# Decoder block: an opening of four weight blocks instead of three, with one partial sum kept between strips

## Chip, core and metric

One Trainium2 chip, one of its cores. The number is the device time of one execution in microseconds (us), the median of several runs. Inputs lie in HBM and the result goes back to HBM inside the measured time.

## What is computed

One layer of a decoder trunk with 256 tokens of width 2048, all in float32. It has three sub-layers: a SwiGLU feed-forward of hidden width 5504, a token mixer, and a second feed-forward. Each is wrapped in an RMS norm before and after and in a shift, a scale and a gate that come from a conditioning vector `c` through one 2048 x 18432 matrix.

```python
def rms_norm(x, g):
    y = x * lax.rsqrt(jnp.mean(x * x, axis=-1, keepdims=True) + EPS)
    return y * g

def swiglu(h, w_in, w_out):
    gate, up = jnp.split(h @ w_in, 2, axis=-1)
    return (jax.nn.silu(gate) * up) @ w_out

def sandwich(x, fn, g_pre, g_post, shift, scale, gate, res_w):
    h = rms_norm(x, g_pre) * (1.0 + scale[:, None]) + shift[:, None]
    y = rms_norm(fn(h), g_post)
    return x + res_w * gate[:, None] * y

def reference(x, c, ada_w, ada_b, norm_g, ffn1_w_in, ffn1_w_out, ...):
    mod = jax.nn.silu(c) @ ada_w[l] + ada_b[l]
    sh1, sc1, gt1, sh2, sc2, gt2, sh3, sc3, gt3 = jnp.split(mod, N_MOD, axis=-1)
    x = sandwich(x, lambda h: swiglu(h, ffn1_w_in[l], ffn1_w_out[l]), ..., sh1, sc1, gt1, 0.5)
    x = sandwich(x, lambda h: token_mixer(h, ...), ..., sh2, sc2, gt2, 1.0)
    x = sandwich(x, lambda h: swiglu(h, ffn2_w_in[l], ffn2_w_out[l]), ..., sh3, sc3, gt3, 0.5)
```

## The kernel before

**The unit of work.** Every large product runs in three passes of a reduced float32 type. ScalarE (ACT) copies a raw weight piece of 128 x 1024 to `w_hi` (rounded), VectorE (DVE) subtracts it from the raw piece to give `w_lo`, and TensorE (PE) adds up hi x hi, hi x lo and lo x hi. One such piece is a *unit*: one ACT copy, one DVE subtraction, 12 matmuls of 512 columns (2 token tiles x 2 chunks x 3 passes). `w_hi` and `w_lo` have four buffers, `w_raw` has four slots of two units. The semaphores `hi_done`, `lo_done` and `pe_used` count units on ACT, DVE and PE. Every engine works down its own list in the order of the code; there is no scheduler, so the order is written out by hand.

**The groups.** Eight units (16 chunks of 128 input rows, 512 output columns) are a group. The first feed-forward is groups 0, 1, 2, ... in turn: a gate block into the PSUM tile `ps_g`, an up block into `ps_u`, then an output group into `ps_y` and `ps_t`. `hidden(j, g, width)` is one such set of three groups, for hidden block j.

**The opening.** Before a unit can be multiplied, its two chunks of x need their shift and scale, which are columns of `mod`. These come from 2 x 2048 x 2048 values of `ada_w` (33.6 MB). The kernel therefore walks the 16 chunks in *strips* (`STRIP_CHUNKS`: 4, 4, 4, 2 and 2 chunks). For each strip DVE multiplies tiles of `ada_w` of 1 MB each (`first_tile` loads them, `first_ada` multiplies them by `cond` and adds them up in an even and an odd accumulator, in `acc` and `odd`); PE adds up the 128 partitions with one-column matmuls against `ones` (`first_sums`, 4 per chunk); DVE turns the sums into `modcol` (`first_columns`); ACT applies them (`first_xt_hi`) and DVE makes the low part (`first_xt_lo`). While PE works on the units of strip s, DVE and the DMA queues work on the tiles of strip s + 1. The opening holds three blocks (groups 0, 1, 2: gate 0 in `ps_g`, up 0 in `ps_u`, gate 1 in `ps_t`), so a strip of 4 chunks has 6 units; the fourth block of the hidden pair (up 1, group 3) follows after the opening as a plain group. `first_sums(s + 1)` stands ahead of the last unit of strip s, and `warm(n, ps)` puts n filler matmuls of 128 columns ahead of it.

**Later tiles.** The other seven ninths of `ada_w` (112 tiles of 1 MB, loaded on GpSimd's queue by `load_ada`) are multiplied on DVE between the units (`ada_unit`). `UNIT_FFN1` is the list of units, counted from the end of the opening, at which one of the 96 tiles of the first feed-forward is due: every 12/5 units. `MODS_LATER` gives their order and their place in `acc`. The sums over partitions of four of these vectors are made by PE transposes and DVE reductions during hidden blocks `ROWS_AT` (`turned_half`, `column_sums`). For hidden blocks 1, 3, 5, 7 (`on_vector`) DVE also transposes the hidden block (`turn_hidden`).

## Time and profile before

| | us |
|---|---|
| median of 3 runs | 1898.13 (1897.89 to 1899.44) |
| the profiled execution | 1899.21 |
| its span | 1897.4 |
| PE busy in the span | 1854.0 (98%) |
| DVE busy | 1495.9 (79%) |
| ACT busy | 856.9 (45%) |
| HBM read | 483.31 MB, 256 GB/s over the span |

The profiled execution is 1.1 us above the median, and 1.8 us of it lie outside the span. PE's share of busy time contains filler matmuls and matmuls at half clock, so it isn't all useful work. Matmul lengths in the rows are those of one instruction with its pipeline; what a matmul costs in a row of them is the distance between starts.

### The profile page before, as it was taken

To read this page: it belongs to the slowest core of one execution; us is meant where nothing else is said; L and a number is where in the kernel's file an instruction comes from. 1 tells how busy PE (TensorE), PEld (TensorE's weight loads), DVE (VectorE), ACT (ScalarE), POOL (GpSimd) and SP (SyncE) were. 2 spreads that over 40 slices of the span, in tenths; PEclk is the share of its full clock that TensorE was granted. 3 is DMA by queue.
4 is the path that set the end of the run, shared out by engine and by line. 5 is a ranking of instruction groups with operands and counts; after the bars stand their busy time and mean duration, and the time that the engine had idled before them with its cause. 6 is when DMAs were issued, how large, how long until landed. Compare 5 with 4: busy or idle time off the path is not lost.

```text
span 1897.4 us, 21957 instructions
## 1 busy us (share of the span) xinstructions
PE 1854.0 (98%) x8743; PEld 1545.2 (81%) x8743; DVE 1495.9 (79%) x1633; ACT 856.9 (45%) x1095; POOL 82.0 (4%) x151
## 2 busy tenths in 40 slices
PE   6999999999999999999999999999999999999997
PEld 6878888888888889877778887888888888888895
DVE  5989989999989989975876587677777785676576
ACT  4244443443443444574666446544444434443443
POOL 0001000000000000010000010000000000000000
PEclk9999999999999999999999999999999999999998
DMA  9999999999998999655444454666776655556552
GB/s 369 369 372 360 341 363 332 353 342 346 356 347 316 389 342 343 246 161 181 149 134 134 162 176 167 231 233 237 250 249 234 240 191 198 189 198 213 175 199 78
DMA packets 208677, 486.84 MB, mean 257 GB/s; under 512 B 8560, under 2 KB 29760, under 8 KB 193472
## 3 DMA queue, kind: packets, MB, share of 16 engines
q1 hardware_dynamic: 191648, 365.72, 55.9%
q0 software_dynamic: 16224, 117.47, 16.5%
q10 hardware_dynamic: 704, 2.25, 0.3%
q8 instruction: 69, 1.13, 0.2%
q14 instruction: 32, 0.26, 0.0%
HBM read 483.31 MB, written 2.10 MB: 256 GB/s over the span
## 4 chain that ended last, share of the span: by engine, by line
PE 83%; DVE 10%; DMA 2%; issue 2%; ACT 1%; SPq 1%; ACTq 0%; DVEq 0%; POOL 0%
PE ps_u L1557 10%; PE ps_u L1559 10%; PE ps_u L1558 10%; PE ps_g L1557 8%; PE ps_g L1559 8%; PE ps_g L1558 8%; PE ps_y L1558 4%; PE ps_y L1559 4%; PE ps_y L1557 4%; PE ps_t L1557 4%; PE ps_t L1559 4%; PE ps_t L1558 4%; DVE w_lo L983 3%; DVE arena L1017 2%; DVE arena L1273 1%
## 5 line engine op out<-in xcount | busy, mean ns | idle before, releaser
L601 ACT ACTIVATE w_hi<-w_raw 128x1024 fp32r<-128x1024 f32 (+2 forms) x604 | 628.5, 1042 | 873.3 <-PE ps_u L1559 303.7
L983 DVE TENSOR_TENSOR w_lo<-w_raw,w_hi 128x1024 fp32r<-128x1024 f32 (+2 forms) x604 | 717.8, 1198 | 313.2 <-ACT w_hi L601 310.9
L1557 PE MATMUL ps_u<-w_hi,xT_hi 128*128 128x512 f32 (+2 forms) x880 | 342.6, 389 | 3.7 <-DVE w_lo L1286 1.4
L1559 PE MATMUL ps_u<-w_hi,xT_lo 128*128 128x512 f32 (+2 forms) x880 | 338.5, 385 | 0.0
L1558 PE MATMUL ps_u<-w_lo,xT_hi 128*128 128x512 f32 (+2 forms) x880 | 338.4, 385 | 0.0
L1557 PE MATMUL ps_g<-w_hi,xT_hi 128*128 128x512 f32 (+1 forms) x816 | 319.0, 391 | 0.7 <-DVE w_lo L983 0.4
L1559 PE MATMUL ps_g<-w_hi,xT_lo 128*128 128x512 f32 (+1 forms) x816 | 314.5, 385 | 0.0
L1558 PE MATMUL ps_g<-w_lo,xT_hi 128*128 128x512 f32 (+1 forms) x816 | 314.2, 385 | 0.0
L1017 DVE SCALAR_TENSOR_TENSOR arena<-ada_raw,cond,arena 128x2048 f32<-128x2048 f32 x108 | 253.3, 2345 | 5.8 <-DMA ada_raw<-in_ada_w 5.7
L1557 PEld LDWEIGHTS ps_u<-w_hi,xT_hi 128*128 128x128 f32 x880 | 165.2, 188 | 37.3 <-issue 3.1
L1559 PEld LDWEIGHTS ps_u<-w_hi,xT_lo 128*128 128x128 f32 x880 | 165.2, 188 | 31.8
L1558 PEld LDWEIGHTS ps_u<-w_lo,xT_hi 128*128 128x128 f32 x880 | 165.3, 188 | 30.3
L1557 PEld LDWEIGHTS ps_g<-w_hi,xT_hi 128*128 128x128 f32 x816 | 153.2, 188 | 34.3 <-DVE w_lo L983 4.0
L1559 PEld LDWEIGHTS ps_g<-w_hi,xT_lo 128*128 128x128 f32 x816 | 153.1, 188 | 29.9
L1558 PEld LDWEIGHTS ps_g<-w_lo,xT_hi 128*128 128x128 f32 x816 | 153.3, 188 | 28.4
L1557 PE MATMUL ps_y<-w_hi,hT_hi 128*128 128x512 f32 x320 | 124.7, 390 | 0.0
L1559 PE MATMUL ps_y<-w_hi,hT_lo 128*128 128x512 f32 x320 | 124.5, 389 | 0.0
L1558 PE MATMUL ps_y<-w_lo,hT_hi 128*128 128x512 f32 x320 | 124.5, 389 | 0.0
L1559 PE MATMUL ps_t<-w_hi,hT_lo 128*128 128x512 f32 x320 | 124.5, 389 | 0.0
L1557 PE MATMUL ps_t<-w_hi,hT_hi 128*128 128x512 f32 x320 | 124.5, 389 | 0.0
L1558 PE MATMUL ps_t<-w_lo,hT_hi 128*128 128x512 f32 x320 | 124.5, 389 | 0.0
L541 POOL DMA_DIRECT2D ada_raw<-in_ada_w x112 | 60.5, 540 | 992.8 <-DVE arena L1017 861.8
(323 smaller groups left out, 1900.0 us busy)
## 6 DMA issues: line engine op xcount, KB each, us to landing
w_raw<-in_ffn_w_in SPq DMA_DIRECT2D x157, 1024.0 KB, 6.2
ada_raw<-in_ada_w POOLq DMA_DIRECT2D x112, 1024.0 KB, 7.1
w_raw<-in_ffn_w_out SPq DMA_DIRECT2D x80, 1024.0 KB, 6.7
w_raw<-in_mix_w_in SPq DMA_DIRECT2D x32, 1024.0 KB, 5.1
ada_raw<-in_ada_w SPq DMA_DIRECT2D x32, 512.0 KB, 9.1
arena<-in_ada_w SPq DMA_DIRECT2D x32, 512.0 KB, 9.6
w_raw<-in_mix_w_out SPq DMA_DIRECT2D x16, 1024.0 KB, 5.0
w_raw<-in_ffn_w_in SPq DMA_DIRECT2D x16, 768.0 KB, 6.1
```

The source lines that it names most:

```text
L541: pool.dma_start(ada_raw[:, a % 2, :], ada_v[k, :, mod * D:(mod + 1) * D]).then_inc(ada_later[a % 2], 16)
L601: nc.scalar.activation(w_hi[:, u % 4, 0:n, 0:width], w_raw[:, s, 2 * hf:2 * hf + n, 0:width], ACT.Copy).then_inc(hi_done, 3 if g in EARLY_ ...
L983: nc.vector.tensor_tensor(w_lo[:, u % 4, 0:n, 0:width], w_raw[:, s, 2 * hf:2 * hf + n, 0:width], w_hi[:, u % 4, 0:n, 0:width].bitcast(F32) ...
L1017: ins = nc.vector.scalar_tensor_tensor(acc[:, pos, :], ada_raw[:, a % 2, :], cond[:, k:k + 1], acc[:, pos, :], ALU.mult, ALU.add)
L1273: ins = nc.vector.scalar_tensor_tensor(part, raw, weight, part, ALU.mult, ALU.add)
L1557: nc.tensor.matmul(o, a_hi[:, k, rows], w_hi[:, b, c, 0:width], start=start, stop=False)
L1558: nc.tensor.matmul(o, a_hi[:, k, rows], w_lo[:, b, c, 0:width], start=False, stop=False)
L1559: ins = nc.tensor.matmul(o, a_lo[:, k, rows], w_hi[:, b, c, 0:width], start=False, stop=stop)
```

## The change

The opening now holds four blocks, the fourth being up 1 (`DFF + NB`), and walks four strips of 4 chunks each. A strip has 8 units. PSUM has room for three blocks beside the column sums, so the fourth (called `KEPT`) is built in `ps_y`, copied by ACT to `partial` (128 x 1024 in `acc`) after the first four units of a strip (`save_partial`), and put back by two float32 matmuls with the identity at the start of the next strip (`take_partial`); in the last strip it is put back into `ps_u`, after the product of the first hidden block has been read from there. PE waits for `modcol_done` at the start of each later strip, and for `partial_saved` ahead of the fillers. The fillers ahead of the column sums are 14 in each strip, where there were 24, 24, 0 and, elsewhere in the fourth strip, 12. ACT makes the first product of strips 1 to 3 (`first_products`) where DVE did. Group 3 is no longer run after the opening. The later tiles of `ada_w` are due every 11/5 units from the end of the opening (unit 32, before unit 24), the first column sums in hidden block 4 instead of 3, and GpSimd's two `start_acc` stand among its loads instead of ahead of them.

```diff
-ROWS_AT = (3, 5, 7, 9)
+ROWS_AT = (4, 5, 7, 9)
...
-STRIP_CHUNKS = ((0, 4), (4, 4), (8, 4), (12, 2), (14, 2))
+STRIP_CHUNKS = ((0, 4), (4, 4), (8, 4), (12, 4))
...
-OPENING = 3
+OPENING = 4
+KEPT = 3
+BLOCK_COLS = (0, DFF, NB, DFF + NB)
+STRIP_UNITS = 2 * OPENING
...
-UNIT_FFN1 = [12 * a // 5 for a in range(6 * KD)]
+UNIT_FFN1 = [11 * a // 5 for a in range(6 * KD)]
...
+def block_of(s, i):
+
+    return (0, 3, 1, 2)[i] if s < STRIPS - 1 else i
...
             for s in range(STRIPS):
                 more = s + 1 < STRIPS
+                first_weights(s, 0)
                 if more:
                     first_tile(s + 1, 0)
...
+                first_weights(s, 1)
                 if more:
                     first_tile(s + 1, 1)
-                first_weights(s, 1)
                 first_weights(s, 2)
-                for i in range(2, STRIP_TILES[s + 1] if more else 0):
+                if more:
+                    first_tile(s + 1, 2)
+                first_weights(s, 3)
+                for i in range(3, STRIP_TILES[s + 1] if more else 0):
                     first_tile(s + 1, i)
...
+            def save_partial(s):
+
+                act.wait_ge(pe_used, STRIP_UNITS * s + 4)
+                nc.scalar.activation(partial, ps_y[:, :, :], ACT.Copy).then_inc(partial_saved, 1)
+
+            def first_products(s):
+
+                act.wait_ge(ada_landed[0], 32 * ((first_count(s, 0) - 1) // 4) + 32)
+                act.wait_ge(ada_done, first_count(s, 0) - 1)
+                need(act, cols_done, s - 1)
+                raw = first_slots[0].rearrange("p (m k n) -> p m k n", m=2, k=2)
+                for k in range(2):
+                    ins = nc.scalar.activation((even, odd)[k][:, s % 2, :, :], raw[:, :, k, :], ACT.Copy, scale=cond[:, k:k + 1])
+                ins.then_inc(ada_done, 1)
...
+            def take_partial(ps):
+
+                for t in range(TILES):
+                    nc.tensor.matmul(ps[:, t, :], ident[:, :], partial[:, t, :], start=True, stop=False)
+
...
             for s in range(STRIPS):
-                start, units = first_units(s)
-                for i in range(units):
-                    if s == STRIPS - 2 and i == 1:
-                        warm(12, ps_y)
-                    if i == units - 1 and s + 1 < STRIPS:
-                        warm((24, 24, 0, 0)[s], ps_y)
+                last = s == STRIPS - 1
+                if s:
+                    pe.wait_ge(modcol_done, s + 1)
+                if s and not last:
+                    take_partial(ps_y)
+                for i in range(STRIP_UNITS):
+                    v, (q, hf) = STRIP_UNITS * s + i, divmod(i, 2)
+                    b, pair = block_of(s, q), 2 * s + hf
+                    ps = (ps_g, ps_u, ps_t, ps_u if last else ps_y)[b]
+                    if last and b == KEPT and hf == 0:
+                        transpose_h(0, 4, 0, ps_g)
+                        take_partial(ps_u)
+                    if i == STRIP_UNITS - 1 and not last:
+                        pe.wait_ge(partial_saved, s + 1)
+                        warm(14, ps_y)
                         first_sums(s + 1)
```

DVE's order from the column sums of strip 1 to the next strip's products, before. Names: `w_lo` is a unit's low part, `bias1` and `modcol` are the columns, `xT_lo` the low part of two chunks of x, `arena<-...cond` a product of a tile of `ada_w`:

```order
L1286 TENSOR_TENSOR w_lo<-w_raw,w_hi 128x1024 x2
L1294 TENSOR_TENSOR bias1<-ps_y,bias1 128x2x4
L1295 COPY modcol<-bias1 128x4
L1296 SCALAR_TENSOR_TENSOR modcol<-bias1,gpre 128x4
L1302 TENSOR_TENSOR xT_lo<-arena,xT_hi 128x512
L1273 SCALAR_TENSOR_TENSOR arena<-ada_raw,cond,arena 128x2x512
L1273 SCALAR_TENSOR_TENSOR arena<-ada_raw,cond,arena 128x1024
L1286 TENSOR_TENSOR w_lo<-w_raw,w_hi 128x1024
L1302 TENSOR_TENSOR xT_lo<-arena,xT_hi 128x512
L1286 TENSOR_TENSOR w_lo<-w_raw,w_hi 128x1024
L1273 SCALAR_TENSOR_TENSOR arena<-arena,cond 128x2x512
```

The same place after:

```order
L1285 TENSOR_TENSOR w_lo<-w_raw,w_hi 128x1024 x2
L1293 TENSOR_TENSOR bias1<-ps_y,bias1 128x2x4
L1294 COPY modcol<-bias1 128x4
L1295 SCALAR_TENSOR_TENSOR modcol<-bias1,gpre 128x4
L1301 TENSOR_TENSOR xT_lo<-arena,xT_hi 128x512
L1285 TENSOR_TENSOR w_lo<-w_raw,w_hi 128x1024
L1301 TENSOR_TENSOR xT_lo<-arena,xT_hi 128x512
L1272 SCALAR_TENSOR_TENSOR arena<-ada_raw,cond,arena 128x1024 x2
L1285 TENSOR_TENSOR w_lo<-w_raw,w_hi 128x1024 x2
L1272 SCALAR_TENSOR_TENSOR arena<-arena,cond 128x1024 x2
L1285 TENSOR_TENSOR w_lo<-w_raw,w_hi 128x1024
L1272 SCALAR_TENSOR_TENSOR arena<-arena,cond 128x1024 x2
```

The single product ahead of the columns is gone from DVE; both `xT_lo` now stand ahead of the next product, and two low parts follow it instead of one.

ACT's order from the last units of strip 0 into strip 1, before:

```order
L781 ACTIVATE w_hi<-w_raw 128x1024 x5
L695 ACTIVATE arena<-arena,modcol 128x256 x2
L698 ACTIVATE xT_hi<-arena 128x512
L781 ACTIVATE w_hi<-w_raw 128x1024
L695 ACTIVATE arena<-arena,modcol 128x256 x2
L698 ACTIVATE xT_hi<-arena 128x512
```

And after, from the first two units of strip 1:

```order
L758 ACTIVATE w_hi<-w_raw 128x1024 x2
L674 ACTIVATE arena<-arena,modcol 128x256 x2
L677 ACTIVATE xT_hi<-arena 128x512
L758 ACTIVATE w_hi<-w_raw 128x1024
L674 ACTIVATE arena<-arena,modcol 128x256 x2
L677 ACTIVATE xT_hi<-arena 128x512
L772 ACTIVATE arena<-ada_raw,cond 128x1024 x2
L758 ACTIVATE w_hi<-w_raw 128x1024 x5
L763 ACTIVATE arena<-ps_y 128x1024
```

Two products of a tile (`arena<-ada_raw,cond`) stand behind the second `xT_hi` and ahead of the strip's other units, and the copy of the kept block (`arena<-ps_y`) behind them.

## Rows read from the trace of the kernel before

**Rows 1.** Page, busy tenths in 40 slices of 47.4 us.
```profile
PE   6999999999999999999999999999999999999997
```
**Rows 2.** Stretches, PE alone: length, PE busy (instructions), granted clock, DMA share, GB/s.
```profile
39.60:49.80 10.20, 7.80 (x25) 0.50 1.05 387
...
70.40:76.90 6.50, 6.50 (x18) 0.50 1.05 388
...
100.90:104.40 3.50, 3.50 (x9) 0.52 1.06 387
...
147.70:170.50 22.80, 22.79 (x104) 1.00 0.94 334
```
**Rows 3.** Stretches, all engines: length; PE, PEld, DVE, ACT, POOL busy; clock, DMA, GB/s.
```profile
66.96:97.03 30.07, 28.77 (x152) 24.94 (x152) 26.75 (x28) 9.58 (x12) 0.00 (x0) 0.89 1.06 384
38.47:141.40 102.93, 96.91 (x504) 82.85 (x504) 89.89 (x109) 36.69 (x47) 3.55 (x4) 0.90 1.05 372
170.00:235.30 65.30, 65.25 (x287) 53.40 (x287) 64.63 (x57) 27.24 (x26) 5.30 (x10) 1.00 0.95 352
235.30:300.70 65.40, 65.40 (x302) 54.49 (x301) 56.57 (x43) 26.26 (x25) 5.30 (x10) 1.00 0.97 357
```
**Rows 4.** Timeline of PE: start, length, line, out<-in, shape, count [idle before].
```profile
44.58 0.77 PE L1790 MATMUL ps_g<-w_hi,xT_hi 128*128 128x512 f32 x1 [2.40 <-ACT xT_hi L698]
...
52.58 0.39 PE L1557 MATMUL ps_u<-w_hi,xT_hi 128*128 128x512 f32 x1
...
60.74 5.52 PE L1655 MATMUL ps_y<-ident 128*128 128x128 f32 x48
67.10 0.38 PE L1780 MATMUL ps_y<-ones,arena 128*128 128x1 f32 x2 [0.84 <-DVE arena L1273]
...
71.06 0.77 PE L1557 MATMUL ps_t<-w_hi,xT_hi 128*128 128x512 f32 x1
...
76.32 0.63 PE L1790 MATMUL ps_g<-w_hi,xT_hi 128*128 128x512 f32 x1
...
156.01 1.04 PE L1621 MATMUL ps_t<-ident,arena 128*128 128x128 f32 x8
...
170.50 0.39 PE L1557 MATMUL ps_y<-w_hi,hT_hi 128*128 128x512 f32 x1
```
**Rows 5.** Timeline of DVE in the second strip.
```profile
66.96 1.41 DVE L1270 TENSOR_SCALAR arena<-ada_raw,cond 128x1024 f32<-128x1024 f32 x2
...
71.29 0.16 DVE L1294 TENSOR_TENSOR bias<-ps_y,bias 128x8 f32<-128x8 f32 x1
...
73.53 0.69 DVE L1302 TENSOR_TENSOR xT_lo<-arena,xT_hi 128x512 fp32r<-128x512 f32 x1 [1.82 <-ACT xT_hi L698]
...
85.19 1.22 DVE L1286 TENSOR_TENSOR w_lo<-w_raw,w_hi 128x1024 fp32r<-128x1024 f32 x1
86.33 4.86 DVE L1273 SCALAR_TENSOR_TENSOR arena<-ada_raw,cond,arena 128x1024 f32<-128x1024 f32 x4
```
**Rows 6.** Timeline of ACT at the same place.
```profile
67.92 2.00 ACT L781 ACTIVATE w_hi<-w_raw 128x1024 fp32r<-128x1024 f32 x2 [14.07 <-DMA w_raw<-in_ffn_w_in]
71.75 1.09 ACT L695 ACTIVATE arena<-arena,modcol 128x256 f32<-128x256 f32 x2 [1.83 <-DVE modcol L1296]
72.87 0.63 ACT L698 ACTIVATE xT_hi<-arena 128x512 fp32r<-128x512 f32 x1
```
**Rows 7.** Timeline of PE in the mixer: float32 matmuls of 256 and 128 columns.
```profile
1031.86 0.59 PE L1910 MATMUL ps_y<-ada_raw,arena 128*128 128x256 f32 x2
1032.29 0.59 PE L1901 MATMUL ps_y<-ada_raw 128*128 128x256 f32 x2
```
**Rows 8.** Timeline of DVE, then of PE, where a hidden block is turned.
```profile
207.41 1.23 DVE L983 TENSOR_TENSOR w_lo<-w_raw,w_hi 128x1024 fp32r<-128x1024 f32 x1
...
208.36 0.39 PE L1559 MATMUL ps_g<-w_hi,xT_lo 128*128 128x512 f32 x1
208.69 0.50 PE L1557 MATMUL ps_g<-w_hi,xT_hi 128*128 128x512 f32 x1
```

More of the change, by code:

```diff
@@ L231, in build @@
         w_landed = [sem(f"w_landed{s}") for s in range(4)]
-        half_landed = [sem(f"half_landed{i}") for i in range(2 * OPENING)]
         ada_landed = [sem(f"ada_landed{s}") for s in range(4)]
@@ L783, in _ @@
             for s in range(STRIPS):
-                start, units = first_units(s)
+                start = STRIP_UNITS * s
                 first_hi(start)
-                if s >= STRIPS - 2:
-                    first_xt_hi(STRIP_CHUNKS[s][0] // 2)
-                    first_hi(start + 1)
-                    first_hi(start + 2)
-                    continue
-                for i in range(1, units):
-                    first_hi(start + i)
-                    if 2 * i - 2 < STRIP_CHUNKS[s][1]:
-                        first_xt_hi(STRIP_CHUNKS[s][0] // 2 + i - 1)
@@ L795, in _ @@
-            act.wait_ge(pe_used, 7 * OPENING + 1)
-            nc.scalar.activation(silu[:, :, :], ps_g[:, :, :], ACT.Silu).then_inc(silu_done, 1)
+                first_hi(start + 1)
+                first_xt_hi(2 * s)
+                first_hi(start + 2)
+                first_xt_hi(2 * s + 1)
+                if s + 1 < STRIPS:
+                    first_products(s + 1)
+                for i in range(3, 6):
+                    first_hi(start + i)
+                if s < STRIPS - 1:
+                    first_hi(start + 6)
+                    first_hi(start + 7)
+                    save_partial(s)
@@ L1031, in y_add, with h_mul @@
                 return f
-            def h_mul(j, g, width, used=None):
+            def h_mul(j, g, width, used=None, ps=ps_u):
                 def f():
@@ L1265, in first_ada @@
                 for k in range(depth):
-                    part = (acc[:, 1:3, chunk:chunk + width], odd[:, s % 2, :, 0:width])[k % 2]
+                    part = (even, odd)[k % 2][:, s % 2, :, 0:width]
                     raw = first_slots[i % 4].rearrange("p (m k n) -> p m k n", m=2, k=depth)[:, :, k, :]
@@ L1339, in _ @@
                 first_columns(s)
-                first_xt_lo(first_xt)
-                if tiles:
-                    first_ada(s + 1, 1)
-                    done = 2
-                for i in range(2, units):
-                    first_lo(start + i)
-                    if 2 * i - 2 < STRIP_CHUNKS[s][1]:
-                        first_xt_lo(first_xt + i - 1)
-                    late = i - units // 2 + 1
-                    upto = 2 + (tiles - 2) * late // (units - units // 2) if tiles and late > 0 else done
-                    for t in range(done, upto):
-                        first_ada(s + 1, t)
-                    done = upto
+                if more:
+                    sums_at[0] = sums_at[1] = (ada_done, first_count(s + 1, 0))
+                first_xt_lo(2 * s)
+                first_lo(start + 2)
+                first_xt_lo(2 * s + 1)
+                if more:
+                    first_ada(s + 1, 1)
+                first_lo(start + 3)
+                first_lo(start + 4)
+                if not more:
+                    first_lo(start + 5)
+                    first_lo(start + 6)
+                    h_mul(0, 0, NB, start + 4)()
+                    first_lo(start + 7)
+                    continue
+                first_ada(s + 1, 2)
+                first_lo(start + 5)
+                first_ada(s + 1, 3)
+                first_lo(start + 6)
+                first_ada(s + 1, 4)
+                first_lo(start + 7)
+                for i in range(5, STRIP_TILES[s + 1]):
+                    first_ada(s + 1, i)
             ffn_dve(0)
@@ L1817, in _ @@
                     pe.wait_ge(xt_lo_done, pair + 1)
-                    unit(xT_hi, xT_lo, 2 * pair, v % 4, 2, NB, lambda t: ps[:, t, :], pair == 0, pair == KD // 2 - 1).then_inc(pe_used, 1)
+                    unit(xT_hi, xT_lo, 2 * pair, v % 4, 2, NB, lambda t: ps[:, t, :], v // STRIP_UNITS == 0 and hf == 0,
+                         pair == KD // 2 - 1 if b < KEPT else hf == 1).then_inc(pe_used, 1)
             ffn_pe(0)
```

124 lines of the change are left out of this document (36 added, 88 removed).

## Prediction

> **What bounds the kernel now.** I read the page's slices first: PE is at nine tenths or more in all slices but the first and the last [rows 1]. A change to the opening can therefore give only what the opening loses. Next the stretches, to see what that is. In the second strip PE is busy 28.8 of 30.07 us, but its clock is 0.89 on the mean, DVE is busy 26.75 us and the DMA engines move 384 GB/s, against 388 at best [rows 2, 3]. So three resources are close to full there, and part of PE's time is fillers. The timeline of PE gives the landmark for the whole sum: the first output group (unit 32) starts at 170.50 us [rows 4], both before and after the change with exactly 32 units behind it. From there to the end the work is the same in both, so what the landmark moves, the end moves.
>
> A unit costs PE 2.72 us at full clock (52.58 to 60.74 us is three units) and 5.26 us at half (71.06 to 76.32) [rows 4]. Two stretches show 0.50 for 10.2 and 6.5 us, one 0.52 for 3.5 us, 1.2 GHz instead of 2.4 GHz [rows 2]. Each follows column sums: those of strip 1 run from 67.10 to 71.06 us [rows 4], 32 instructions that use the array little.
>
> **What is removed and added on PE.** Fillers: 72 before and 54 after in and ahead of the sums (12 of them ahead of the first in both), at 5.52/24 = 0.23 us each [rows 4]: 4.1 us less. The return of the kept block: six float32 matmuls of 512 columns. None of this width stands in the trace. The nearest is one of 256 columns, 0.43 us from start to start [rows 7]; 0.43 is the lower bound (no growth with width) and 1.7 the upper (half clock), and I take twice the row, 0.86 each, since a 256-column one is half the work: 1.7 us per return, 5.2 us in all. Eight transposes (1.04 us by their row [rows 4], of which I count 0.8, since the last one's pipeline overlaps the next matmul) and all 32 units stay. So PE's list gets 1.1 us longer; what can be won is idle time and clock.
>
> **DMA.** A strip now loads 8 tiles and 4 weight pieces, 12.58 MB, before 11.5. At 388 GB/s [rows 2] that is 32.4 us, before 29.7, and the measured 30.07 is close to that.
>
> **DVE's chain, the new limit.** Let E be the moment when PE goes on after the sums (71.06 us in strip 1). Columns start at 71.29, ACT's shift and scale at 71.75, `xT_lo` at 73.53 [rows 5, 6]. On ACT then follow in order: the next unit's copy (2.00/2 = 1.0), the second `xT_hi` (1.75, from 71.75 to 73.50), and the new products, two activations of 1024 that I price by the copy at 1.0 each [rows 6]; their bounds are 0.5 and 1.5, from the smaller activations and with an extra wait for a tile. DVE's first product of the strip waits for them: E + 2.4 + 1.0 + 1.75 + 2.0 = E + 7.1. From there DVE has 7 tiles of 2.4 us (4.86 us for two) and 5 low parts of 1.14 (85.19 to 86.33) [rows 5], 22.5 us, till the strip's last tile, on which the next sums wait. That makes E + 29.5, and with 3.6 us of sums at full clock (16 groups of four instructions) a period of 33.1 us, where 30.07 stood. The product taken off DVE is the cheap one, 1.41 us [rows 5], and it now waits behind ACT's other work.
>
> PE's own path in this period: one unit 2.7, the return 1.7, seven units 19.1, 14 fillers 3.2, together 26.7 us. It has 2.8 us of slack, so a stretch at half clock after the sums is paid there with idle time, except in the last strip. `partial_saved` ends while PE is in the strip's fifth or sixth unit, so it costs nothing; if ACT were 8 us late it would. `modcol_done` ends 0.7 us after E, under unit 7 of the strip.
>
> **The sum.** The first sums end at about 42.0 us, as now (PE then waits 2.40 us for `xT_hi`, till 44.58 [rows 4]). DVE's chain gives the second sums at 42.0 + 29.5 = 71.5 us, before 67.10; PE is there at 52.58 + 5 x 2.72 + 3.2 = 69.4 and idles 2.1 us. Third sums: 71.5 + 33.1 = 104.6. Fourth: 137.7, ending at 141.3. Then one unit (2.7), eight units (21.8), a return (1.7) and the transposes (0.8): 168.3 us. That is the floor, 2.2 us ahead of 170.50.
>
> The clock comes on top. In three of the five sums now it falls, and where it falls inside them the rest takes twice as long: each sums 0 to 1.8 us more, I take 0.9, three times 2.7 us on the chain. After the last sums PE has no slack, and the loss is 1.7 us (a 3.5 us stretch) to 3.3 (6.5 us) [rows 2]; I take 2.4. Landmark 168.3 + 2.7 + 2.4 = 173.4, or +2.9 us.
>
> Here the fillers matter. Before, the sums of strip 1 followed 5.5 us of fillers and 0.84 us of idle time; after, 3.2 us of fillers and 2.1 us of idle time, so fewer matmuls stand ahead of the array's quiet time. The Trainium skill, "TensorE: Matmul & The Clock Gate", section "HAM oscillation — how this bites in real kernels", says that a wait between bursts makes the gate throttle again, so that the next burst starts cold. The trace agrees on the second burst (0.50 from 70.40 us), and by that rule every sums here would end in a slow stretch, the case of the second rival below; a kernel with its clock up through the sums would stay at the floor.
>
> **After the opening.** A tile every 11/5 units instead of 12/5 is 10.9 instead of 10 in 24 units, 2.1 us more of DVE in 65.3 us. DVE is busy 64.6 us in the stretch from 170 us and 56.6 in the next [rows 3]: it alternates, because it transposes every other hidden block. In the full one PE already waits: DVE's low part from 207.41 us ends when PE needs it, and the start at 208.69 comes 0.33 us after the one before instead of 0.23 [rows 8]. In the new order I count the same place 0.6 us later, and the one after it too: +0.7 us. The column sums of block 4 fall on such a block (two reductions, 2.4 us of DVE), but PE's own sixteen transposes there, at up to 1.04 us for eight [rows 4], give most of it back. DMA demand rises by one tile in 65 us, to 368 GB/s at 352 now [rows 3], under the 388 it can do. The tiles end 11 units sooner, which lightens the last hidden block: -0.5 us, an estimate, since DVE's waits there are of that size. GpSimd's two `start_acc` stand in a gap of 5 to 8 us between loads. Net +0.2.
>
> **The total.** 1899.2 (the profiled execution) + 2.9 + 0.2 = 1902.3; against the median of 1898.1, which lies 1.1 lower, 1901.2. I say 1901.
>
> **Rivals.** (1) The clock stays up through the sums. The longer busy stretch of a strip (eight units instead of six) speaks for it. Against it: the sums stay 3.6 us long and fillers got fewer. Landmark 168.3, +0.2 later: 1896.1. (2) The clock falls in each of the three sums early and stays low for 6.5 us, as in the first strip (10.2 us at 0.50 [rows 2]). 3 x 1.8 on the sums, 3.3 at the end, and 0.6 twice where the slack of 2.8 us doesn't cover the loss: 168.3 + 9.9 = 178.2, +7.7, so 1906. It decides as soon as the stretch covers more than half of two sums. (3) DVE or DMA gives out later: at 97% and 11/5, each of the four transposed blocks could cost PE 1 to 2 us instead of 0.3, and in the opening 12 pieces a strip could get only 372 GB/s (the mean of the opening [rows 3]), 33.8 us and 0.7 us more per strip. Together +4 on the forecast: 1905. (4) DVE's chain isn't the limit, because ACT's products come sooner and slots fill earlier; then PE's path counts: second sums at 69.4, a period of 26.7 + 3.6 = 30.3, landmark 161 to 164, and 1890. Against it: the seven tiles and eight low parts alone are 26 us, and E waits for sums that wait for them.
>
> **Chances.** Forecast 0.54 (1899 to 1904; a fifth of it beyond 0.2%), rival 1 0.13, rival 2 0.17, rival 3 0.13, rival 4 0.03. A measurement of this kernel can tell about 0.2%, or 3.8 us, from no change. Faster by more: 0.04 (rival 4 and a corner of rival 1). Slower by more: 0.11 + 0.15 + 0.11 = 0.37. The rest, 0.59, is within 0.2%. The range reaches from just above rival 1, 1897, to rival 2, 1906.
>
> **What would show it.** In the profile after: sums starting near 71.5, 105 and 138 us (a period of 33, DVE's last tile ending just ahead of each); ACT's products ending 7 us after each sums; PE idle 2 us before the second sums and under 3 before the others; two float32 matmuls of 512 columns taking 1.7 us; a landmark near 173 us; clock stretches of 0.50 right after each sums; and PE's waits for `w_lo` near unit 46. I'm wrong if the period is below 31 us (then the chain was mis-ordered), if a landmark below 169 us shows (then the clock held), or if the landmark is right and the end isn't (then the ada tiles' pace after the opening decides).

## The result and the profile after

The kernel after took **1909.28 us** (median of six runs, 1906.49 to 1910.10), where the kernel before took 1898.41 us beside it. The ratio is 1.0055, with a 95% interval of 1.0043 to 1.0066: slower by 10.9 us. The prediction was 1901.0 us with a range of 1897 to 1906, so the time lies above its range, and the forecast that it would stay within 0.2% of the kernel before was wrong as well.

The profiled execution took 1910.09 us, its span 1908.3 us, against 1897.4 before. The landmark (the first output group, unit 32) stands at 177.58 us, where it stood at 170.50 us [rows 4]. So 7.1 us were lost up to the landmark and 3.8 us behind it (1730.7 us from the landmark to the span's end, before 1726.9). These two sums are what is to be explained.

The page's slices of the kernel after, in slices of 47.7 us. PE is as full as in [rows 1]; only the granted clock is lower in the second and third slice (8 tenths), where the page of before has 9:

```profile
PE   6999999999999999999999999999999999999997
...
PEclk9889999999999999999999999999999999999999
```

Stretches of PE in the kernel after, to be set beside [rows 2]: length, PE busy (instructions), granted clock, DMA share, GB/s. The first is the first column sums; then each later column sums and the stretch behind it. A window that holds 33 instructions reaches a little beyond the 32 of the sums, so a length in the text is taken from the timeline: from the start of the first sums row to the start of the matmul behind the last.

```profile
37.51:41.00 3.49, 3.49 (x34) 1.00 1.06 387
70.77:77.61 6.84, 6.84 (x32) 0.50 1.05 385
77.61:82.00 4.39, 4.39 (x14) 0.66 1.05 387
107.40:113.80 6.40, 6.40 (x33) 0.54 1.05 387
113.80:120.00 6.20, 6.20 (x18) 0.65 1.05 387
143.50:148.70 5.20, 5.17 (x33) 0.69 1.05 408
148.70:155.00 6.30, 6.30 (x22) 0.72 0.95 372
```

The timeline of PE around the three later column sums and at the landmark. Sixteen rows of this kind make one column sums; the first two and the matmul behind the last are shown:

```profile
64.07 3.29 PE L1643 MATMUL ps_y<-ident 128*128 128x128 f32 x28
70.77 0.59 PE L1761 MATMUL ps_y<-ones,arena 128*128 128x1 f32 x2 [3.41 <-DVE arena L1272]
71.22 0.56 PE L1762 MATMUL ps_y<-ones,arena 128*128 128x1 f32 x2
...
77.61 0.77 PE L1545 MATMUL ps_t<-w_hi,xT_hi 128*128 128x512 f32 x1
...
107.38 0.38 PE L1761 MATMUL ps_y<-ones,arena 128*128 128x1 f32 x2 [1.48 <-DVE arena L1272]
...
113.77 0.77 PE L1545 MATMUL ps_t<-w_hi,xT_hi 128*128 128x512 f32 x1
...
143.53 0.38 PE L1761 MATMUL ps_y<-ones,arena 128*128 128x1 f32 x2 [0.81 <-DVE arena L1272]
...
148.65 0.77 PE L1545 MATMUL ps_t<-w_hi,xT_hi 128*128 128x512 f32 x1
...
177.58 0.39 PE L1545 MATMUL ps_y<-w_hi,hT_hi 128*128 128x512 f32 x1
```

The reader is to see three things. The 28 instructions of the 14 fillers are followed by 3.41 us in which PE waits for DVE's last tile. Two sums instructions then start every 0.43 us instead of every 0.22 us (1.2 GHz, granted clock 0.50, instead of 2.4 GHz), so the first of the three later column sums take 6.84 us, the next 6.39 and the last 5.12, where those from 67.10 us before took 3.96 us [rows 4]. Only the first of the three are slow from their first row on: the second fall to half clock at their third row (107.84 us) and the third at their ninth (145.34 us). And from the end of one column sums to the start of the next it is 29.8 us both times (77.61 to 107.38, 113.77 to 143.53).

DVE in the same strip, the answer to [rows 5]:

```profile
77.79 0.17 DVE L1293 TENSOR_TENSOR bias<-ps_y,bias 128x8 f32<-128x8 f32 x1 [4.81 <-PE ps_y L1762]
...
80.04 0.69 DVE L1301 TENSOR_TENSOR xT_lo<-arena,xT_hi 128x512 fp32r<-128x512 f32 x1 [1.82 <-ACT xT_hi L677]
...
84.81 2.48 DVE L1272 SCALAR_TENSOR_TENSOR arena<-ada_raw,cond,arena 128x1024 f32<-128x1024 f32 x2 [1.48 <-ACT arena L772]
...
102.45 4.87 DVE L1272 SCALAR_TENSOR_TENSOR arena<-arena,cond 128x1024 f32<-128x1024 f32 x4
```

ACT ahead of it, the answer to [rows 6]:

```profile
79.92 1.04 ACT L758 ACTIVATE w_hi<-w_raw 128x1024 fp32r<-128x1024 f32 x1
80.87 1.08 ACT L674 ACTIVATE arena<-arena,modcol 128x256 f32<-128x256 f32 x2
81.98 0.63 ACT L677 ACTIVATE xT_hi<-arena 128x512 fp32r<-128x512 f32 x1
82.51 2.18 ACT L772 ACTIVATE arena<-ada_raw,cond 128x1024 f32<-128x1024 f32 x2
```

DVE stands still 4.81 us for the sums, of which 3.2 us are their half clock (6.84 for 3.6 us), and waits 1.48 us more for ACT's products, which stand behind the copy of a weight piece and the second `xT_hi`.

Behind the landmark the timeline of PE shows its waits for DVE's low parts, the answer to [rows 8]. These are all rows up to 760 us with such a wait; the kernel before has one there, of 0.64 us at 755.82 us:

```profile
216.12 0.50 PE L1545 MATMUL ps_g<-w_hi,xT_hi 128*128 128x512 f32 x1 [0.30 <-DVE w_lo L983]
...
222.70 0.47 PE L1545 MATMUL ps_u<-w_hi,xT_hi 128*128 128x512 f32 x1 [0.43 <-DVE w_lo L983]
...
353.40 0.50 PE L1545 MATMUL ps_g<-w_hi,xT_hi 128*128 128x512 f32 x1 [0.77 <-DVE w_lo L983]
...
623.31 0.50 PE L1545 MATMUL ps_g<-w_hi,xT_hi 128*128 128x512 f32 x1 [1.88 <-DVE w_lo L983]
...
749.12 0.44 PE L1545 MATMUL ps_g<-w_hi,xT_hi 128*128 128x384 f32 x1 [0.87 <-DVE w_lo L983]
```

They make 4.25 us (4.7 us from the landmark to the end, where before has 1.0). The first four fall in or right behind the units in which DVE transposes the hidden blocks 1 (units 44 to 46), 3 and 7, the last near the end of the first feed-forward. The loss is complete there: from the landmark to the matmul that waits 0.20 us for DVE, at 807.97 us here and at 797.12 us before, it is 630.39 against 626.62 us, 3.8 us more.

### The profile page after: what moved, and what is told of

It reads as the page before. It is cut to its first block, busy times and chain, and to the rows that moved or that the text cites. A ratio compares the mean times of both kernels' runs of the same rounds, so it can differ in the third digit from the quotient of the medians.

```text
span 1908.3 us, 21898 instructions
## 1 busy us (share of the span) xinstructions
PE 1859.9 (97%) x8719; PEld 1549.5 (81%) x8719; DVE 1489.4 (78%) x1608; ACT 866.1 (45%) x1104; POOL 81.7 (4%) x151
## 4 chain that ended last, share of the span: by engine, by line
PE 80%; DVE 13%; issue 3%; ACT 2%; DMA 1%; ACTq 0%; DVEq 0%; POOL 0%
PE ps_u L1545 9%; PE ps_u L1547 9%; PE ps_u L1546 9%; PE ps_g L1545 8%; PE ps_g L1547 8%; PE ps_g L1546 8%; DVE w_lo L983 4%; PE ps_t L1545 3%; PE ps_t L1546 3%; PE ps_t L1547 3%; PE ps_y L1547 3%; PE ps_y L1545 3%; PE ps_y L1546 3%; DVE arena L1017 3%; DVE arena L1272 2%
## 5 line engine op out<-in xcount | busy, mean ns | idle before, releaser
L586 ACT ACTIVATE w_hi<-w_raw 128x1024 fp32r<-128x1024 f32 (+2 forms) x596 | 620.5, 1042 | 869.4 <-PE ps_u L1547 300.6
L983 DVE TENSOR_TENSOR w_lo<-w_raw,w_hi 128x1024 fp32r<-128x1024 f32 (+2 forms) x596 | 709.7, 1199 | 307.8 <-ACT w_hi L586 305.5
L1545 PE MATMUL ps_u<-w_hi,xT_hi 128*128 128x512 f32 (+2 forms) x856 | 333.4, 389 | 1.2 <-issue 0.8
L1547 PE MATMUL ps_u<-w_hi,xT_lo 128*128 128x512 f32 (+2 forms) x856 | 329.2, 385 | 0.0
L1546 PE MATMUL ps_u<-w_lo,xT_hi 128*128 128x512 f32 (+2 forms) x856 | 329.0, 384 | 0.0
L1545 PEld LDWEIGHTS ps_u<-w_hi,xT_hi 128*128 128x128 f32 x856 | 160.7, 188 | 33.5 <-issue 4.2
L1547 PEld LDWEIGHTS ps_u<-w_hi,xT_lo 128*128 128x128 f32 x856 | 160.6, 188 | 30.9
L1546 PEld LDWEIGHTS ps_u<-w_lo,xT_hi 128*128 128x128 f32 x856 | 160.8, 188 | 29.7 <-issue 0.2
```

The source lines that it names most:

```text
L586: nc.scalar.activation(w_hi[:, u % 4, 0:n, 0:width], w_raw[:, s, 2 * hf:2 * hf + n, 0:width], ACT.Copy).then_inc(hi_done, 3 if g in EARLY_ ...
L983: nc.vector.tensor_tensor(w_lo[:, u % 4, 0:n, 0:width], w_raw[:, s, 2 * hf:2 * hf + n, 0:width], w_hi[:, u % 4, 0:n, 0:width].bitcast(F32) ...
L1545: nc.tensor.matmul(o, a_hi[:, k, rows], w_hi[:, b, c, 0:width], start=start, stop=False)
L1546: nc.tensor.matmul(o, a_hi[:, k, rows], w_lo[:, b, c, 0:width], start=False, stop=False)
L1547: ins = nc.tensor.matmul(o, a_lo[:, k, rows], w_hi[:, b, c, 0:width], start=False, stop=stop)
```

## The experiments

Landmark and rest (from the landmark to the span's end) are read from the one profiled execution of each kernel; times are medians, ratios are to the kernel before in the same comparison. Where an execution's landmark and the median don't say the same, the median counts. Of the single edits to the kernel after, only experiment 3 has an interval clear of the kernel after's own; the medians of 1, 2, 6 and 12 moved by 1.6 to 2.7 us with intervals that overlap it, and what these four show, they show in their profiles.

| kernel | landmark us | rest us | median us | ratio to before (95%) |
|---|---|---|---|---|
| before | 170.50 | 1726.9 | 1898.4 to 1899.3 | |
| after | 177.58 | 1730.7 | 1909.28 | 1.0055 (1.0043 to 1.0066) |
| 1: after, 28 fillers | 175.65 | 1729.7 | 1906.92 | 1.0041 (1.0026 to 1.0056) |
| 2: after, pace 12/5 | 176.87 | 1733.1 | 1911.93 | 1.0066 (1.0049 to 1.0083) |
| 3: after, product on DVE | 171.90 | 1729.6 | 1903.66 | 1.0029 (1.0017 to 1.0040) |
| 4: 1, 2 and 3 together | 174.55 | 1734.5 | 1910.21 | 1.0059 (1.0044 to 1.0074) |
| 5: before, 14 fillers | 174.56 | 1726.0 | 1902.29 | 1.0017 (1.0008 to 1.0027) |
| 6: after, wide sums | 174.85 | 1731.1 | 1907.65 | 1.0044 (1.0029 to 1.0059) |
| 7: 6 and 3 together | 164.46 | 1730.2 | 1897.39 | 0.9992 (0.9983 to 1.0002) |
| 8: 7, pace 23/10 | 164.06 | 1730.6 | 1896.47 | 0.9983 (0.9974 to 0.9993) |
| 9: before, wide sums | 170.93 | 1726.9 | 1899.27 | 0.9999 (0.9990 to 1.0009) |
| 10: 7, first block sums in block 3 | 163.90 | 1729.9 | 1898.58 | 0.9997 (0.9987 to 1.0007) |
| 11: 7, tiles spread | 165.11 | 1726.2 | 1893.33 | 0.9971 (0.9959 to 0.9982) |
| 12: after, tiles spread | 177.11 | 1726.8 | 1907.07 | 1.0039 (1.0026 to 1.0053) |

My theory was that two things cost the opening, the clock in the column sums (fewer fillers, more idle time ahead of them) and ACT's product in DVE's chain, and that the pace of the later tiles costs the rest. The rivals were that only one of the two acts in the opening, and that the rest suffers from the longer opening and not from the pace.

### 1. Twice the fillers

```diff
-                        warm(14, ps_y)
+                        warm((28, 28, 28)[s], ps_y)
```

> The changed kernel with 28 fillers instead of 14 ahead of each of the three later column sums (3.2 us more of filler matmuls each). Theory A (the clock): the three sums take 6.84, 6.4 and 5.1 us in the changed kernel because too little stands ahead of them, and at full clock they take 3.6; they go back to 3.6 to 4.5 us, the units after the sums are still partly slow, and the time falls by 5 to 8 us, to 1901 to 1904. Rival B (DVE's chain alone): the sums' length doesn't matter because the strip's period is set by VectorE and the loads; the time changes by less than 2 us, or rises by up to 2 us since TensorE has 3.2 us more to do per strip.

The timeline of PE shows the sums of strip 2 right behind the fillers, without a wait, and in stretches:

```profile
71.69:75.20 3.51, 3.51 (x33) 1.00 1.05 384
75.20:80.00 4.80, 4.80 (x15) 0.64 1.06 389
```

The column sums take 3.6 us (71.69 to 75.28) instead of 6.84, at 2.4 GHz (granted clock 1.00); the two later ones take 4.2 and 3.5. The clock then falls in the unit behind them (0.64), where the kernel after has it low too (0.66). The fillers are not free: 14 more are 3.2 us on PE's path, which now sets the start of the sums (71.69 instead of 70.77). What is left is 1.9 us at the landmark and 2.4 us in the median. So the fillers that the change took away held the clock, and putting them back is worth little, since PE has to make time for them. The sums came out as theory A said; the time did not, 2.4 us less instead of 5 to 8. More fillers also leave no wait ahead of the sums, so this run can't tell the work of the fillers from the missing wait.

### 2. The pace of before

```diff
-UNIT_FFN1 = [11 * a // 5 for a in range(6 * KD)]
+UNIT_FFN1 = [12 * a // 5 for a in range(6 * KD)]
```

> The changed kernel with the later tiles due every 12/5 units again instead of every 11/5. Theory (VectorE's pace after the opening): TensorE's waits for the low parts, 4.7 us after the opening in the changed kernel against 1.0 us before, fall to 1 to 1.5 us, the opening's landmark (first output group at 177.6 us) stays, and the time falls by 3 to 4 us, to 1905 to 1906. Rival (the waits come from where the column sums and the transposed blocks fall, not from the pace): the time stays within 1 us of 1909.

A miss for both forecasts: 1911.93 us. The rest got longer, 1733.1 instead of 1730.7 us. PE's waits for `w_lo` behind the landmark went from 4.7 down to 2.9 us, but a new wait of 2.4 us, for DVE's `xT_lo`, stands at the end of the first feed-forward: counted from unit 32 instead of 24, the last tile falls on unit 260, in the last output group (from unit 256 on), and DVE makes it (2.34 us from 791.35 us) right ahead of that `xT_lo`. The old pace from the new start is therefore no undo of this part. The experiment didn't settle the rest; experiments 11 and 12 did.

### 3. The first product on DVE again

`first_products` is left out and DVE makes the first product of strips 1 to 3, ahead of its columns:

```diff
-                if s + 1 < STRIPS:
-                    first_products(s + 1)
...
-                first_columns(s)
                 if more:
-                    sums_at[0] = sums_at[1] = (ada_done, first_count(s + 1, 0))
+                    first_ada(s + 1, 0)
+                first_columns(s)
```

> The changed kernel with the first product of strips 1 to 3 back on VectorE, ahead of the column arithmetic, in the time in which VectorE waits for the sums. Theory (the chain through ScalarE): 2.0 us go from each of the three periods, since VectorE's second product no longer waits 7.2 us after the sums for ScalarE's, but 5.2: the sums start near 68.8, 103.5 and 138, the landmark falls by 5 to 6 us, and the time goes to 1903 to 1905, if the clock behaves as in the changed kernel. Rival (loads are the limit: 12 pieces a strip): the period stays within 0.5 us of 36.5 and the time within 1.5 us of 1909.

The landmark came 5.7 us sooner, the median 5.6 us, inside the theory's 1903 to 1905. DVE behind the first of the later sums, which end at 74.04 us:

```profile
79.67 2.48 DVE L1260 SCALAR_TENSOR_TENSOR arena<-ada_raw,cond,arena 128x1024 f32<-128x1024 f32 x2
```

It goes on with its second products 5.6 us after the end of the sums, where the kernel after did 7.2 us after it (77.61 to 84.81). The 1.41 us of the product itself are hidden behind PE's column sums, during which DVE has little else to do. PE's wait ahead of the sums went from 3.41 to 0.44 us, and these sums stayed at full clock (3.6 us). The later two still fell (5.0 and 5.3 us), though PE waited only 0.79 us ahead of each.

### 4. The three together

> The three edits together: 28 fillers, pace 12/5, first product on VectorE. If the three causes add up: minus 6 (clock), minus 3.5 (pace), minus 5 (chain, of which 28 fillers eat some, since TensorE's own path of 26.7 + 3.2 + 3.6 = 33.5 us per strip then sets the period): 1896 to 1899, level with the kernel before. If TensorE's path with 28 fillers binds fully, the gain of the chain is lost and the time is 1899 to 1902.

A miss: 1910.21 us, no better than the kernel after. It carries the 2.4 us of experiment 2 at the end of the first feed-forward (2.8 here), and its landmark, 174.55, is later than with the product alone: with DVE's chain shorter, 28 fillers put PE's own path on the critical one (it waits for nothing ahead of any of the three sums, which take 3.5, 4.3 and 3.5 us). Edits that each repair one limit don't add up when one of them spends the slack that another wins.

### 5. Fewer fillers in the kernel before

```diff
-                        warm((24, 24, 0, 0)[s], ps_y)
+                        warm((14, 14, 0, 0)[s], ps_y)
```

> The kernel before with 14 instead of 24 fillers ahead of the sums of strips 1 and 2 and nothing else changed. Theory (fillers hold the clock through the sums): with 2.3 us of fillers fewer TensorE idles 3.1 us or more ahead of these sums, the sums fall to half clock and take 5 to 6.8 us instead of 3.6 to 4.0, and since here too VectorE's columns wait for them, the landmark at 170.5 us comes 2 to 5 us later: 1900 to 1903. Rival (in three blocks the strip has slack from the loads, so longer sums are absorbed): 1898 to 1899.

This is one part of the change done alone. PE in the kernel with this edit:

```profile
65.77 0.38 PE L1780 MATMUL ps_y<-ones,arena 128*128 128x1 f32 x2 [2.85 <-DVE arena L1273]
66.01 0.56 PE L1781 MATMUL ps_y<-ones,arena 128*128 128x1 f32 x2
...
72.40 0.77 PE L1557 MATMUL ps_t<-w_hi,xT_hi 128*128 128x512 f32 x1
```

The sums start 1.3 us sooner than in [rows 4] and end 1.3 us later: 6.63 us instead of 3.96. The next sums take 6.84 us behind a wait of 3.52 us. In the kernel before they took 3.59, behind a wait of 1.30 us and 24 fillers:

```profile
97.17 0.38 PE L1780 MATMUL ps_y<-ones,arena 128*128 128x1 f32 x2 [1.30 <-DVE arena L1273]
...
100.76 0.55 PE L1557 MATMUL ps_t<-w_hi,xT_hi 128*128 128x512 f32 x1
```

The landmark moved by 4.1 us, the median by 3.2 (ratio 1.0017, 1.0008 to 1.0027). Ten fillers fewer per strip cost time, although they are work that computes nothing.

### 6. Wide column sums

The ones vector has 128 columns instead of one, each chunk writes 128 equal columns, and DVE reads the first of them:

```diff
-                        col = ps_y[:, 0, m * KD + k:m * KD + k + 1]
-                        nc.tensor.matmul(col, even[:, s % 2, m, c * P:(c + 1) * P], ones[:, 0:1], start=True, stop=False)
-                        ins = nc.tensor.matmul(col, odd[:, s % 2, m, c * P:(c + 1) * P], ones[:, 0:1], start=False, stop=True)
+                        col = ps_y[:, m, c * P:(c + 1) * P]
+                        nc.tensor.matmul(col, even[:, s % 2, m, c * P:(c + 1) * P], ones[:, :], start=True, stop=False)
+                        ins = nc.tensor.matmul(col, odd[:, s % 2, m, c * P:(c + 1) * P], ones[:, :], start=False, stop=True)
```

> The changed kernel with the column sums made by matmuls of 128 equal columns of ones instead of one column, in the same number of instructions; only the first column of each result is read. The weight load of the float32 sums takes as long as 128 columns do (one-column pairs and the fillers of 128 columns both come every 0.22 to 0.23 us), so at full clock the sums take 3.7 us either way, but the array works during them. Theory A (the clock falls because the array is quiet during the sums): the clock stays up through the sums and through the units after them, the three sums take 3.6 to 3.8 us instead of 6.84, 6.4 and 5.1, the landmark falls from 177.6 to 169 to 172 us, the time to 1901 to 1904. Rival C (the idle wait ahead of the sums, 3.4 us in strip 1, lowers the clock whatever the sums do): the first of them stays slow and the time is above 1906.

Stretches of PE, each column sums and what follows it:

```profile
71.00:76.30 5.30, 5.30 (x33) 0.68 1.05 385
76.30:80.00 3.70, 3.70 (x17) 1.00 1.05 387
106.07:112.60 6.53, 6.53 (x33) 0.54 1.05 387
112.60:120.00 7.40, 7.40 (x31) 1.00 1.05 387
142.36:147.70 5.34, 5.34 (x33) 0.68 1.06 410
```

The units behind the sums are at full clock now (1.00, where the kernel after has 0.66 and 0.65), but the sums themselves still are not: ahead of each PE waits about 3 us for DVE (3.17, 2.95 and 2.90 us). The time, 1907.65 us, is what rival C said. So idle time of about 3 us ahead makes even wide sums slow, and one-column sums make what follows them slow. The two don't split the loss cleanly, though: one-column sums fall also behind short waits (1.48 and 0.81 us in the kernel after, 0.79 us in experiment 3), about as long as the waits of 1.30 and 0.84 us behind which, with 24 fillers instead of 14, the kernel before took only 3.59 and 3.96 us. How much of that is the fillers and how much the one column, no run separates. The landmark won 2.7 us, the median 1.6.

### 7. Wide sums and the product on DVE

> Wide sums and the first product on VectorE. If clock and chain are the two causes in the opening and add up: sums from 70.4 us on at a period of 31 to 31.5 us, landmark 163 to 166 us, before 170.5; after the opening the pace still costs 2.7 us: 1894 to 1897. If the loads of 12 pieces a strip (32.4 us at 388 GB/s) bind instead, the period is 32.5 us or more, the landmark 167 to 168 and the time 1897 to 1899.

Stretches at the three column sums, all engines, columns as in [rows 3]:

```profile
69.83:73.50 3.67, 3.67 (x33) 3.67 (x33) 3.54 (x4) 0.00 (x0) 0.00 (x0) 1.00 1.05 384
...
101.72:105.39 3.67, 3.67 (x33) 3.67 (x33) 3.55 (x4) 0.04 (x1) 0.00 (x0) 1.00 1.06 388
133.62:137.29 3.67, 3.67 (x33) 3.67 (x33) 2.21 (x2) 0.60 (x1) 0.53 (x1) 1.00 1.08 411
```

All three sums take 3.6 us at 2.4 GHz (the windows of 3.67 us hold the first instruction of the next unit too), PE waits 1.4 to 1.6 us ahead of each, and the period is 31.9 us, where the kernel after has 36.6 and 36.2. The landmark is at 164.46 us, 13.1 us sooner than in the kernel after and 6.0 us sooner than in the kernel before. The edits alone gave 5.7 and 2.7 us; together they give more, since the shorter chain also takes away the idle time that the wide sums alone still suffered from. This settles the opening: its loss is the clock in the sums and ACT's place in the chain. The loads, at 386 GB/s in this strip, don't set the period: the forecast for that case was 32.5 us or more, and DVE's rows in the strip show no wait for a tile. The landmark is where the first forecast had it (163 to 166), the period 0.4 us above its 31 to 31.5. Behind the landmark almost nothing was won (1730.2 us for 1730.7), so the time, 0.4 us above the forecast of 1894 to 1897, only came back to that of before.

### 8 and 10. Two small moves behind the opening

Experiment 8 takes a pace of 23/10 in experiment 7's kernel, experiment 10 does the first column sums of a block in block 3 instead of 4:

```diff
-ROWS_AT = (4, 5, 7, 9)
+ROWS_AT = (3, 5, 7, 9)
```

> The kernel with wide sums and the first product on VectorE, with the later tiles due every 23/10 units (the last at unit 250) instead of 11/5 (241). If the loss of 3.3 us after the landmark is the density of the tiles over all 24 units, it falls by 1 to 2 us: 1895 to 1896.5. If it is where the tiles fall among the transposes of the turned blocks, the sum of TensorE's waits for low parts stays at 3 to 5 us, only at other units, and the time is within 1 us of 1897.4.

> The kernel with wide sums and the first product on VectorE, with the first column sums in hidden block 3 again, which is not transposed on VectorE, instead of block 4, which is. Theory (two reductions of 1.2 us on top of a transposed block): TensorE's wait of 1.1 us in the turned block 4 goes to 0.2, the others stay (0.7, 0.4, 1.9), the time falls by 0.7 to 1 us. Rival (TensorE waits for the tile of unit 65 instead): it loses 1 to 3 us in block 3 and the time rises by that.

Neither moved the rest by more than 0.4 us (1730.6 and 1729.9 us), and both medians lie within 1.2 us of experiment 7's. The waits for `w_lo` up to 760 us are 3.2 and 3.3 us, where experiment 7 has 4.1. Even steps still put tiles between DVE's transposes, so a slightly slower pace is no cure. In experiment 10 the wait of 1.1 us at the second turned block came down to 0.6 us, so the place of the block's column sums is a small part of the loss, not its cause. That is read from the fastest of its ten executions (1895.59 us); the other nine lie at 1898.3 to 1899.8, and its median is 1.2 us above experiment 7's, where 0.7 to 1 us less was expected. What its other executions lose, no profile shows.

### 9. Wide sums in the kernel before

> The kernel before with wide sums alone. Its clock falls at 70.4 and 100.9 us would go, which saves 3.2 and 1.7 us of TensorE, but they stand where TensorE has 5.5 us of fillers as slack in the same strip. Theory (in the kernel before the loads and VectorE set the strip's period of 30.1 us): the time stays within 1 us of 1898.4. Rival (the clock costs there too): 1894 to 1896.

The edit is that of experiment 6. The stretch after the sums of strip 1, at 0.50 before [rows 2], is at 1.00 now, and the median is 1899.27 us against 1899.07, ratio 0.9999 (0.9990 to 1.0009). In that kernel the slow stretch lies in PE's slack, which fillers fill. The clock gave nothing back where PE wasn't late.

### 11 and 12. The tiles spread around the turned blocks

The 96 later tiles (in both experiments; the 64 in the second expectation is a slip) are spread evenly over the units 32 to 251 (the last falls on unit 249), leaving out the three units in which DVE transposes, for each of the hidden blocks 1, 3, 5 and 7:

```diff
-UNIT_FFN1 = [11 * a // 5 for a in range(6 * KD)]
+TURNED = [8 * (3 * j - 1) + u for j in (2, 4, 6, 8) for u in (4, 5, 6)]
+FREE_UNITS = [u - 8 * OPENING for u in range(8 * OPENING, 252) if u not in TURNED]
+UNIT_FFN1 = [FREE_UNITS[len(FREE_UNITS) * a // (6 * KD)] for a in range(6 * KD)]
```

> The kernel with wide sums and the first product on VectorE, with the 96 later tiles spread evenly over units 32 to 249 but none at the units 4, 5 and 6 of the four groups in which VectorE transposes a hidden block. Theory (the turned groups are where VectorE gives out): the waits for low parts of 4.5 us in all fall below 1 us, and with the opening's gain of 6 us the time is 1892.5 to 1894.5, faster than the kernel before. Rival (VectorE or the loads are too full everywhere): waits of 3 us and more remain, and the time stays above 1896.

> The kernel after with one change: its 64 later tiles are spread evenly over units 32 to 249, with none at the three units of each turned block in which DVE transposes. The opening is that of the kernel after. Theory (the 3.8 us behind the landmark are tiles that fall on DVE's transposes, and nothing else): landmark unchanged at 177.6 us, the rest 1726 to 1727 us instead of 1730.7, PE's waits for w_lo behind the opening below 1.5 us instead of 4.7, total 1905.3 us, ratio to the kernel before 1.0035. Rival (they come from the longer opening, which leaves weights or slots behind and which the faster kernels with wide sums had already shed): the rest stays at 1729 to 1731 us, total 1908 to 1909. The two differ by 3.8 us at the rest, which one profile shows.

In experiment 12, which has this edit alone, the opening is that of the kernel after (landmark 177.11 us) and the rest is 1726.8 us, as before's 1726.9. PE doesn't wait for `w_lo` between 177 and 760 us at all; two waits of 0.7 and 0.9 us follow in the last block, where before has one of 0.6. In all, the waits for `w_lo` behind the landmark are 2.1 us, where less than 1.5 was expected, and 1.4 us in experiment 11, where less than 1 was. DVE at the place of the first wait, in the kernel after:

```profile
209.53 1.23 DVE L983 TENSOR_TENSOR w_lo<-w_raw,w_hi 128x1024 fp32r<-128x1024 f32 x1
210.67 2.35 DVE L1017 SCALAR_TENSOR_TENSOR arena<-ada_raw,cond,arena 128x2048 f32<-128x2048 f32 x1
213.05 1.78 DVE L1062 STREAM_TRANSPOSE spare<-arena 32x256 f32<-32x256 f32 x4
214.84 1.23 DVE L983 TENSOR_TENSOR w_lo<-w_raw,w_hi 128x1024 fp32r<-128x1024 f32 x1
```

and in experiment 12:

```profile
209.05 1.23 DVE L985 TENSOR_TENSOR w_lo<-w_raw,w_hi 128x1024 fp32r<-128x1024 f32 x1
210.31 1.78 DVE L1064 STREAM_TRANSPOSE spare<-arena 32x256 f32<-32x256 f32 x4
212.11 1.23 DVE L985 TENSOR_TENSOR w_lo<-w_raw,w_hi 128x1024 fp32r<-128x1024 f32 x1
```

A tile (2.35 us) between two transposes makes the next low part start at 214.84 instead of 212.11 us, and PE is there first. The rival, that the longer opening leaves something behind, is out: the same opening runs here. The median shows less of it than the profiles do: 1907.07 against 1909.28 us, 2.2 us instead of 3.9. The profiled execution of experiment 12 is 1.3 us below its median, that of the kernel after 0.8 us above. In experiment 11 it shows whole: 1893.33 us against 1897.39, with a rest of 1726.2 us for 1730.2, and the slowest of its six executions (1895.01 us) is faster than the fastest of experiment 7's ten (1896.48). That kernel, the opening of four blocks with the product on DVE, wide sums and spread tiles, beats the kernel before by 5.9 us (ratio 0.9971, 0.9959 to 0.9982).

## Why the prediction was wrong

Taken by its own steps, in us:

| step | predicted | measured |
|---|---|---|
| first column sums end | 42.0 | 41.0 |
| end of sums to the next sums | 29.5 each | 29.8 each |
| length of the three later sums | 4.5 each | 6.84, 6.39, 5.12 |
| end of the last sums to the landmark | 29.4 | 28.9 |
| landmark | 173.4 | 177.58 |
| behind the landmark | +0.2 | +3.8 |

**Right: the chain.** DVE's chain is the limit of the opening. It was priced at the end of the sums plus 7.1 us till DVE's next products and came out at 7.2 (77.61 to 84.81); its whole length was 0.3 us more than said each time. ACT's two products took 2.18 us for 2.0. The second sums were forecast for 71.5 us and started at 70.77. The return of the kept block took 1.7 us, as said: four instructions, whose row is 1.88 us long; 1.31 us from its start to the next matmul, and that one's successor comes 0.4 us later than usual. Rival 4 (the chain isn't the limit) is out, and so is rival 1 (the clock stays up).

**Wrong: the length of the sums.** This is the first term that failed. I wrote "each sums 0 to 1.8 us more, I take 0.9". The three were 3.2, 2.8 and 1.5 us longer than 3.6, together 7.5 us instead of 2.7. The upper bound itself was at fault: it took for granted that the clock falls no sooner than halfway, while a fall at the first pair doubles all of the 3.6 us, which is what happened in the first of the three. The sign of it stood in the prediction itself, 2.1 us of idle time and fewer fillers ahead of the sums, and I noted it without raising the term. Experiment 5 prices it in the kernel before (6.63 us instead of 3.96, and 6.84 instead of 3.59), experiment 1 undoes it. The other terms up to the landmark cancel: -1.0 for the first sums, +0.8 for three times the chain, -0.5 for the last stretch. With +4.8 for the sums that makes +4.1 of the 4.2 us. The -1.0 is chance: the clock happened to stay up in the first sums of this execution, and in experiment 12, with the same opening, it fell in them.

The rule weighed ahead of the result, in the Trainium skill, "TensorE: Matmul & The Clock Gate", section "HAM oscillation — how this bites in real kernels" (a wait between bursts makes the next burst start cold), is borne out here behind the long waits: after 3.41 us of waiting the first pair of sums already runs at half clock, and in experiment 6 wide matmuls behind waits of about 3 us are slow too. The row that I gave for it in the kernel before does not show it: the sums from 67.10 us, behind a wait of 0.84 us, started at 2.4 GHz and fell 3.2 us later. Nor does it cover the second and third sums of the kernel after, which began at 2.4 GHz behind 1.48 and 0.81 us and fell inside. Rival 2, 1906 us, had the mechanism right and, through the same bound of 1.8 us, the price too low: with 7.5 for its 5.4 us it comes to 1908.

**Wrong: the pace behind the opening.** I counted +0.7 us at the first turned block and gave it back by an estimate of -0.5. The waits are 0.7 us at that block, as counted, but 0.8, 1.9 and 0.9 us follow later (the block in between has none, the last is no turned block); the failed step is that one block was worked out and the others were taken to be no worse. Rival 3 described this mechanism with 1 to 2 us in each of four blocks. (Its sum was wrong: by its own terms, four times 0.7 to 1.7 and three times 0.7, it comes to 4.9 to 8.9 us above the forecast, not 4.) Its other half, a lower DMA rate that lengthens the strips, didn't show: the chain took 29.8 us each time, as its work on DVE and ACT says. Experiment 12 shows the mechanism alone, experiment 11 its worth. PE's listed waits for `w_lo` differ by 2.6 us between the kernel after and experiment 12, the rest by 3.9; where the other 1.3 us lie is not shown.

**The whole.** The forecast misses 1909.28 by 8.3 us: 4.2 at the landmark, 3.6 behind it, and 0.5 in rounding and in how the profiled execution stands to the median (0.8 us above it, not 1.1). Rival 2 and one half of rival 3 came true together, and I had priced each as if the other stayed out; a range that left both in at once would have reached 1910.

What stays open: in the kernel after and in experiment 12 the openings are the same, and yet the clock fell in other places (the first sums at 1.00 in one and 0.74 in the other, the second 6.84 and 5.21 us long). One profile therefore tells the clock's stretches to no better than 1 to 2 us, and why the fall comes early in one execution and late in the other, no run told. What starts the fall inside one-column sums behind a short wait stays open with it.

## What to carry to other kernels

Work that stands on another engine's critical chain is priced at the place where it waits, not by its own length: 1.41 us moved from DVE to ACT cost 1.6 us per strip in the chain, and more through the clock. Before taking fillers away, look at what follows the wait that they filled: if the chain goes through it, as here, a slow stretch there is paid in full, and where PE has slack it costs nothing (experiment 9). A due list in even steps should be laid beside the other work of the same engine, block by block, and steered around the heavy places: that was worth 4 us here.

## What was unexpected of the hardware

- Column sums in float32 against 128 columns of ones take 3.59 us (experiment 7), as against one (3.59 us from 97.17 us before), both at full clock and behind a wait: the width from 1 to 128 costs nothing that can be seen. Behind wide sums the units ran at full clock (1.00 in experiments 6 and 7, against 0.65 to 0.72 behind narrow ones in the kernel after).
- Wide sums behind 2.9 to 3.2 us of idle time ran at a granted clock of 0.54 to 0.68 on the mean, with 1.00 again just behind them (experiment 6); behind 1.4 to 1.6 us (experiment 7) and 1.7 and 2.3 us of idle time (experiment 9) they ran at 1.00. Experiment 11, with experiment 7's opening, once waited 3.23 us, and those sums took 5.22 us for 3.6.
- Fourteen fillers less per strip, 3.2 us of matmuls that compute nothing, and the wait that stands in their place are the difference between column sums of 6.84 and of 3.6 us (experiment 1).
